# A decode trunk on one core: four cache copies move from the dilated stage to the compressed stage, and the long ones lose their interleaved cut

## Chip, cores, metric

One Trainium2 chip, one core. The metric is the device time of one execution in microseconds (us).

## The reference

One transformer layer for two request groups that share the weights: a prompt of 512 tokens and 8 sampled requests of 4 tokens with 4096 positions of past. In total 544 token columns, D = 1024, float32.

```
h = RMSNorm(x); z = h @ w_in                       # one projection for all head groups and gates
A  o_cmp (keys summarised by an MLP over 32 rows, stride 16), o_sel (16 chosen blocks), o_win (512)
B  three dilated windows: (128,1), (512,4), (2048,16), merged by their denominators
C  gelu(u) * (tril(W_s) LN(gelu(v)) + b)
m = sum_i sigmoid(g_i) * (o_i @ w_branch_i);  x = x + m @ w_out
x = x + relu(RMSNorm(x) @ w_up)**2 @ w_down;  y = RMSNorm(x)
```

Among the outputs are the key/value caches of the sampled requests after the step: each is the old cache shifted by the 4 new rows, `kv_ext[:, -window:]`. For the third dilated group that is 2048 rows of 1024 numbers (8 MB) for each of 8 requests; the second has 512 rows, the first 128, the sliding window 512 rows of 256. The shift is pure copying from DRAM to DRAM and needs nothing that the kernel computes.

## The kernel before

The program is a row of blocks. Each block gives every engine its own instruction list, and no engine enters the next block before all have left the one before. The blocks that matter here:

- **Stage 1** (L451 to L717): the first norm and 19 weight units of 512 KB each. A unit is 128 partitions by 1024 numbers (4096 bytes for a partition) and is used by 16 matmuls of 272 columns in `t_tile` (L439). Units lie in a ring of 9 slots, `wring`. SyncE (SP) issues the first 9 at once, then one whenever TensorE has let go of the unit that held the slot (`load_units`, L319). So unit u is issued 9 units ahead of its use. After them SP loads `w1`, the weights of the key summary.
- **Stage 2** (L1245 to L1365), "the compressed stage": attention of the prompt, interleaved with the key summary of the sampled requests. Its food is 32 chunks of 1 MB, each made of 8 pages of 128 KB chosen by a page table: `load_chunk` (L1034) issues one DMA for each page, 128 rows of 1024 bytes. A chunk lies in one of three buffers (made out of `wring`), so SP may be three chunks ahead. TensorE first does a bias sum (L1329) and half of the prompt's own summary (L743), then chunk 0, the other half (L743), then chunks 1, 2 and 3, and from there one chunk (L1051) for each of 32 attention blocks. TensorE does all this in one written order: a chunk that is late holds everything behind it.
- **Stage 3** (L1384 to L1490), "the dilated stage": four turns. A turn projects 9 weight units and then does attention on them. SP reloads each slot as soon as its unit is used, for the next turn, about a turn ahead.
- Stage 4 (from L1964) is the attention of the sampled requests, which reads the caches by both SP and GpSimd (POOL) DMA queues. Then come the merge of the branches and the feed-forward network, which are matmuls with weights from the ring. The last block only waits for outputs.

The cache copies are issued by POOL, in a list of 32: 8 of `dil3` (8176 KB each), 8 of `dil2` (2032 KB), 8 of `dil1` (496 KB), 8 of `win` (508 KB). `bulk_copies(pool, n)` (L301) issues the next n of the list. Before every copy of even number it waits until all issued so far have landed, so at most two are in flight. Copies 0 to 4 are issued in stage 1, after the constants and the page table have landed; copies 5 to 31 in stage 3.

In a copy the leading dimension, 16, picks the DMA engine. For `dil3` the view is cut as `(m a n) -> a m n` with m = 73: engine a takes 73 separate runs of 1792 numbers (7168 bytes), which alternate with the runs of the other engines. For the others m is 1: one unbroken run for each engine.

Of the kernel before, what the change touches and what calls it, by code (L numbers as in the profile page):

```python
# [26 lines left out]
S = 4  # L27
# [229 lines left out]
def trunk(nc, t):  # L257

    ctx = ExitStack()
    with ctx:  # L260
# [28 lines left out]
        def ring_slot(wr, u):  # L289
            return wr[:, u % RING, :]  # L290
# [10 lines left out]
        def bulk_copies(eng, n):  # L301

            for name, b in bulk[sent["n"]:sent["n"] + n]:
                src, dst = t["cache_" + name], t["new_" + name]
                w, c = src.shape[1], src.shape[2]
                n_el = (w - S) * c
                if sent["n"] and sent["n"] % 2 == 0:
                    eng.wait_ge(sm["bulk_done"], 16 * sent["n"])

                m = 73 if name == "dil3" else 1  # L310
                eng.dma_start(  # L311
                    dst[b, 0:w - S, :].rearrange("w c -> (w c)").rearrange(
                        "(m a n) -> a m n", a=16, m=m),
                    src[b, S:w, :].rearrange("w c -> (w c)").rearrange(
                        "(m a n) -> a m n", a=16, m=m),
                ).then_inc(sm["bulk_done"], 16)
                sent["n"] += 1

        def load_units(sp, wr, u0, n):  # L319

            for u in range(u0, u0 + n):
                if u >= RING:
                    sp.wait_ge(sm["w_used"], u - RING + 1)
                sp.dma_start(ring_slot(wr, u), t["w"][u]).then_inc(w_landed[u % RING], 16)
# [126 lines left out]
        with nc.Block() as block:  # L451
            @block.sync
            def _(sp):
                sp.dma_start(con[:, 0:C_HEAD], t["con"][:, 0:C_HEAD]).then_inc(sm["const_landed"], 16)
                sp.dma_start(norm_g[:, :, :], t["norm_g"]).then_inc(sm["const_landed"], 16)
                for k in range(KD):
                    sp.dma_start(xT[:, k, :], t["xT"][:, k, :]).then_inc(x_landed[k], 16)
                load_units(sp, wr, 0, RING)
                sp.dma_start(con[:, C_HEAD:], t["con"][:, C_HEAD:]).then_inc(s_sgl, 16)
                sp.dma_start(row[:, :], t["row"]).then_inc(s_sgl, 16)  # L460
                sp.dma_start(ln_gb[:, 0, :], t["ln_g"].to_broadcast([P, 512])
                             ).then_inc(s_sgl, 16)
                sp.dma_start(ln_gb[:, 1, :], t["ln_b"].to_broadcast([P, 512])
                             ).then_inc(s_sgl, 16)
                sp.dma_start(wsT[:, :, :], t["wsT"]).then_inc(s_sgl, 16)
                sp.dma_start(ws4[:, :, :], t["ws4"]).then_inc(s_sgl, 16)
                sp.dma_start(bs[:, :, :], t["bs"]).then_inc(s_sgl, 16)
                sp.dma_start(half[:, :], t["half"]).then_inc(s_sgl, 16)
                sp.dma_start(pt[:, :], t["page_table"]).then_inc(s_sgl, 16)
                load_units(sp, wr, RING, U_DIL - RING)  # L470

                sp.dma_start(w1[:, :, :, :], t["w1"]).then_inc(s_cw, 16)
                sp.dma_start(w2[:, :, :], t["w2"]).then_inc(s_cw, 16)
                sp.dma_start(pe_t[:, :, :], t["pe_t"]).then_inc(s_cw, 16)
                sp.dma_start(b1[:, :], t["b1"]).then_inc(s_cw, 16)

                sp.wait_ge(s_t_read, 14)
                sp.wait_ge(s_t_readS, 10)
                sp.dma_start(t["kvT"], kvT[:, :, :]).then_inc(sm["out_done"], 16)
                sp.dma_start(t["kvS"], kvS[:, :, :]).then_inc(sm["out_done"], 16)  # L480

                sp.wait_ge(s_gate, 1)
                for i in range(24):
                    g, r, c = i // 12, i // 3 % 4, i % 3
                    sp.dma_start(t["scr_gate"][:, g, :, r:r + 1, c].rearrange("b s o -> o b s"),
                                 gate_t[i:i + 1, SEQ:NT].rearrange("o (b s) -> o b s", s=S),
                                 allow_slow_non_contiguous=True).then_inc(s_scr, 16)
                sp.wait_ge(s_tr_read, 3)
                sp.dma_start(t["scr_v"], newn[:, 0:2, :]).then_inc(s_scr, 16)
                for i in range(2):  # L490
                    for b in range(B):
                        sp.dma_start(t["new_win"][b, 512 - S:512, P * i:P * i + P],
                                     newn[S * b:S * b + S, 2 + i, :]).then_inc(sm["store_done"], 16)
                sp.wait_ge(s_scr, 16 * 25)
                sp.dma_start(bgate[:, :, :], t["scr_gate"].rearrange(
                    "(t j) g s r c -> (j g s r) t c", t=2)).then_inc(s_rows, 16)
                sp.wait_ge(s_v_ready, NI + 1)
                sp.dma_start(t["sgu_v"], vn[0:NS, NI, :]).then_inc(sm["out_done"], 16)
                sp.wait_ge(s_rows, 16)

            @block.gpsimd
            def _(pool):

                pool.wait_ge(s_sgl, 16 * 9)
                bulk_copies(pool, 5)

            @block.scalar
            def _(act):
# [525 lines left out]
        def load_chunk(sp, c):  # L1034
            b, q = c // 4, c % 4
            if c >= 3:
                sp.wait_ge(s_x, c - 2)
            for i, page in enumerate(page_numbers(mybir.EngineType.SP, b * PAGES + 8 * q, 8)):
                sp.dma_start(cxb[c % 3][:, 256 * i:256 * i + 256],
                             t["cmp_pages"][bass.ds(page, 1), :, :].rearrange("o p n -> (o p) n")  # L1040
                             ).then_inc(s_xl[c % 3], 16)
# [203 lines left out]
        with nc.Block() as block:  # L1245
            @block.sync
            def _(sp):
                for c in range(CHUNKS):
                    load_chunk(sp, c)
                sp.wait_ge(s_x, CHUNKS)  # L1250
                load_units(sp, wr, U_DIL, RING)

            @block.scalar
            def _(act):
# [129 lines left out]
        with nc.Block() as block:  # L1384
# [28 lines left out]
            @block.gpsimd  # L1413
            def _(pool):
                bulk_copies(pool, len(bulk) - sent["n"])
# [1041 lines left out]
```

## Time and profile before

| | |
|---|---|
| median of 3 runs | 2205.29 us (2202.71 to 2210.73) |
| profiled execution: its own time | 2202.71 us |
| its span in the trace | 2201.0 us |
| TensorE matmul busy | 1996.7 us, 91% |
| mean granted TensorE clock | 0.92 |
| DMA moved | 308.92 MB, mean 140 GB/s |
| copies and other POOL transfers (q0) | 24000 packets, 129.62 MB |
| SP transfers (q1) | 116330 packets, 178.06 MB |

The span is the execution as the profiler saw it; the time is the device's, 1.7 us more. Stage borders, read from the first instructions of the stages: stage 1 from 0 to 203 us, stage 2 to 615 us, stage 3 to about 1100 us. In the packet counts a copy's descriptors and its semaphore writes are packets of their own (16 semaphore writes for each DMA), and a packet is counted in the stretch in which it starts.

### The profile page before, as it was taken

The numbers are of one execution on the slowest core, as the hardware profiler recorded it, in microseconds if no ns is written. First come the engines' busy times: TensorE is split into PE (matmuls) and PEld (weight loads), VectorE is DVE, ScalarE is ACT, GpSimd is POOL, SyncE is SP. The second block draws the span as 40 slices with busy tenths as digits, with TensorE's granted clock in tenths as the row PEclk, the third lists the DMA queues.
The fourth block names the chain that finished last, engine by engine and source line by source line (L and its number), as shares of the span: only waits on it lengthen the run. The fifth ranks groups of instructions, "written<-read, shape, count | busy, mean of one in ns | idle before, by whom it ended". The sixth has DMA issues, their size and how long they took to land. (4 is left out here: it accounts for less than half of the span.)

```text
span 2201.0 us, 28805 instructions
## 1 busy us (share of the span) xinstructions
PE 1996.7 (91%) x10842; PEld 1571.7 (71%) x10842; DVE 480.1 (22%) x1241; ACT 340.1 (15%) x894; POOL 174.9 (8%) x312
## 2 busy tenths in 40 slices
PE   6999999999899999999854666999997999999997
PEld 3786988988776777768611235787776888878886
DVE  3311144434503122140523300100112010100001
ACT  3200133333402112030301210000001000000000
POOL 0000000000000010000066761000000000000000
PEclk8996999999998988979766678999999999999999
DMA  9996233332279860200089997112111121222211
GB/s 318 337 325 201 79 95 97 94 90 87 106 248 345 306 244 19 96 1 0 31 303 309 311 328 277 67 57 86 67 38 77 58 76 67 76 67 69 75 48 41
DMA packets 140425, 308.92 MB, mean 140 GB/s; under 512 B 18661, under 2 KB 85544, under 8 KB 138794
## 3 DMA queue, kind: packets, MB, share of 16 engines
q1 hardware_dynamic: 116330, 178.06, 23.9%
q0 software_dynamic: 24000, 129.62, 17.1%
q8 instruction: 57, 0.93, 0.2%
q14 instruction: 38, 0.31, 0.0%
HBM read 296.89 MB, written 102.57 MB: 181 GB/s over the span
## 5 line engine op out<-in xcount | busy, mean ns | idle before, releaser
L1051 PE MATMUL bank<-wring,w 128*128 128x128 f32 x2048 | 244.2, 278 | 0.0
L1051 PEld LDWEIGHTS bank<-wring,w 128*128 128x128 f32 x2048 | 236.2, 194 | 4.7 <-issue 4.6
L444 PE MATMUL bank<-hT,wring 128*128 128x272 f32 (+1 forms) x816 | 195.8, 393 | 4.2 <-ACT obT L938 2.7
L447 PE MATMUL bank<-hT,wring 128*128 128x272 f32 (+1 forms) x816 | 195.3, 392 | 0.0
L444 PEld LDWEIGHTS bank<-hT,wring 128*128 128x128 f32 (+1 forms) x816 | 153.2, 188 | 39.1 <-issue 6.4
L447 PEld LDWEIGHTS bank<-hT,wring 128*128 128x128 f32 (+1 forms) x816 | 153.6, 188 | 33.4
L1619 POOL DMA_DIRECT2D ring<-in_sel_pages x256 | 139.6, 546 | 359.7 <-issue 317.9
L2347 PE MATMUL bank<-aT,wring 128*128 128x272 f32 x512 | 159.2, 393 | 1.7 <-DVE aT L2303 1.7
L2351 PE MATMUL bank<-aT,wring 128*128 128x272 f32 x512 | 159.1, 392 | 0.0
L2330 PE MATMUL bank<-hT,wring 128*128 128x272 f32 x512 | 125.0, 398 | 10.7 <-DVE hT L435 10.7
L2333 PE MATMUL bank<-hT,wring 128*128 128x272 f32 x512 | 122.6, 392 | 0.0
L2330 PEld LDWEIGHTS bank<-hT,wring 128*128 128x128 f32 x512 | 98.8, 193 | 31.9 <-issue 11.1
L2347 PEld LDWEIGHTS bank<-aT,wring 128*128 128x128 f32 x512 | 97.2, 190 | 22.1 <-issue 2.1
L2333 PEld LDWEIGHTS bank<-hT,wring 128*128 128x128 f32 x512 | 97.3, 190 | 20.1
L2351 PEld LDWEIGHTS bank<-aT,wring 128*128 128x128 f32 x512 | 97.3, 190 | 20.1
L2206 PE MATMUL bank<-hT,wring 128*128 128x272 f32 x384 | 94.1, 399 | 9.0 <-DVE gm L2171 5.3
L2206 PEld LDWEIGHTS bank<-hT,wring 128*128 128x128 f32 x384 | 73.9, 193 | 25.7 <-issue 6.6
L2209 PE MATMUL bank<-hT,wring 128*128 128x272 f32 x384 | 91.9, 392 | 0.0
L2209 PEld LDWEIGHTS bank<-hT,wring 128*128 128x128 f32 x384 | 73.0, 190 | 15.0
L1437 DVE COPY dq<-bank 128x240 f32<-128x240 f32 x36 | 14.7, 408 | 289.8 <-PE bank L447 289.8
L311 POOL DMA_DIRECT2D out_new_dil<-in_cache_dil x24 | 14.4, 605 | 780.3 <-POOLq L1245 458.7
L2303 DVE TENSOR_TENSOR aT<-rl 128x544 f32 x32 | 23.2, 725 | 216.2 <-ACT rl L2288 216.2
(301 smaller groups left out, 2234.4 us busy)
## 6 DMA issues: line engine op xcount, KB each, us to landing
wring<-in_w SPq DMA_DIRECT2D x163, 512.0 KB, 3.3
out_new_dil<-in_cache_dil POOLq DMA_DIRECT2D x8, 8176.0 KB, 35.4
wring<-in_cmp_pages SPq DMA_DIRECT2D x256, 128.0 KB, 2.1
ring<-in_sel_pages POOLq DMA_DIRECT2D x256, 64.0 KB, 4.0
ring<-in_sel_pages SPq DMA_DIRECT2D x256, 64.0 KB, 3.9
out_new_dil<-in_cache_dil POOLq DMA_DIRECT2D x8, 2032.0 KB, 11.8
ring<-in_dil_k SPq DMA_DIRECT2D x9, 1024.0 KB, 8.0
ring<-in_dil_k POOLq DMA_DIRECT2D x9, 1024.0 KB, 7.4
```

The lines of the kernel that those rows point to most:

```text
L444: pe.matmul(banks[n % 2][0:m, 0:HT], w[:, k * P:k * P + m], hT[:, k, 0:HT], start=(k == 0), stop=(k == KD - 1))
L447: last = pe.matmul(banks[2 + n % 2][0:m, 0:HT], w[:, k * P:k * P + m], hT[:, k, HT:NT], start=(k == 0), stop=(k == KD - 1))
L1051: last = pe.matmul(banks[5 + c % 2][:, P * part:P * part + P].rearrange("p (g a s) -> p g a s", g=G, s=8), w1[:, kv, 8 * hf + jj, :], x[:, ...
L1437: dve.tensor_copy(dq[:, n, HT:SEQ], banks[2 + n % 2][:, 0:SEQ - HT])
L1619: eng.dma_start(slot[:, j, P * i:P * i + P], t["sel_pages"][bass.ds(page, 1), :, P * kv:P * kv + P].rearrange("o p n -> (o p) n")).then_in ...
L2206: pe.matmul(banks[n % 2][:, 0:HT], w[:, k * P:k * P + P], hT[:, k, 0:HT], start=(k == 0), stop=(k == KD - 1))
L2209: last = pe.matmul(banks[2 if n % 2 == 0 else 7][:, 0:HT], w[:, k * P:k * P + P], hT[:, k, HT:NT], start=(k == 0), stop=(k == KD - 1))
L2303: dve.tensor_tensor(aT[:, bass.ds(j * 8 + n, 1), :].rearrange("p o q -> p (o q)"), rl[:, n % 2, :], rl[:, n % 2, :], ALU.mult).then_inc(s_ ...
L2330: pe.matmul(banks[n % 2][:, 0:HT], w[:, k * P:k * P + P], hT[:, k, 0:HT], start=(k == 0), stop=(k == KD - 1))
L2333: last = pe.matmul(banks[2 + n % 2][:, 0:HT], w[:, k * P:k * P + P], hT[:, k, HT:NT], start=(k == 0), stop=(k == KD - 1))
L2347: mm = pe.matmul(banks[3 + n][:, 0:HT], w[:, k * P:k * P + P], aT[:, kk, 0:HT], start=(kk == 0), stop=(kk == 31))
L2351: last = pe.matmul(banks[5 + n][:, 0:HT], w[:, k * P:k * P + P], aT[:, kk, HT:NT], start=(kk == 0), stop=(kk == 31))
```

## The change

The copies of `dil3` are no longer cut in 73 interleaved runs: every copy is now `(a n) -> a n`, so each DMA engine takes one unbroken run of 130816 numbers (523264 bytes) of a `dil3` copy. Stage 1 issues 4 copies instead of 5. Stage 2, where POOL had no instructions, gets a POOL list that issues the next 4 (numbers 4 to 7, the last of `dil3`). Stage 3 issues what is left, 24 copies instead of 27. The waits before even numbers stay.

```diff
@@ bulk_copies
-
-                m = 73 if name == "dil3" else 1
                 eng.dma_start(
-                    dst[b, 0:w - S, :].rearrange("w c -> (w c)").rearrange(
-                        "(m a n) -> a m n", a=16, m=m),
-                    src[b, S:w, :].rearrange("w c -> (w c)").rearrange(
-                        "(m a n) -> a m n", a=16, m=m),
+                    dst[b, 0:w - S, :].rearrange("w c -> (w c)").rearrange("(a n) -> a n", a=16),
+                    src[b, S:w, :].rearrange("w c -> (w c)").rearrange("(a n) -> a n", a=16),
                 ).then_inc(sm["bulk_done"], 16)
@@ stage 1, gpsimd
                 pool.wait_ge(s_sgl, 16 * 9)
-                bulk_copies(pool, 5)
+                bulk_copies(pool, 4)
@@ stage 2
                 load_units(sp, wr, U_DIL, RING)
+
+            @block.gpsimd
+            def _(pool):
+                bulk_copies(pool, 4)
```

## Rows read from the trace of the kernel before

**Rows 1.** Page, busy shares in 40 slices of 55 us.
```profile
PE   6999999999899999999854666999997999999997
PEclk8996999999998988979766678999999999999999
DMA  9996233332279860200089997112111121222211
```

**Rows 2.** Windows: width, busy us of PE, PEld, DVE, ACT, POOL, granted clock, DMA share, GB/s.
```profile
60.00:94.00 34.00, 34.00 (x140) 25.32 (x139) 11.76 (x22) 9.53 (x23) 0.00 (x0) 1.00 0.95 353
94.00:156.00 62.00, 62.00 (x272) 51.42 (x271) 15.70 (x47) 6.68 (x15) 1.60 (x2) 1.00 0.95 331
203.00:615.00 412.00, 401.06 (x3048) 359.80 (x3048) 157.82 (x561) 125.01 (x420) 0.00 (x0) 0.95 0.31 94
615.00:823.00 208.00, 196.56 (x853) 152.91 (x853) 48.70 (x124) 29.63 (x69) 14.09 (x27) 0.90 0.87 300
```

**Rows 3.** Timeline of POOL: start, us, line, what, count, idle before and releaser.
```profile
30.91 1.79 POOL L311 DMA_DIRECT2D out_new_dil<-in_cache_dil  x2 [30.32 <-DMA pt<-in_page_table]
94.46 1.60 POOL L311 DMA_DIRECT2D out_new_dil<-in_cache_dil  x2 [61.77 <-DMA out_new_dil<-in_cache_dil]
...
712.78 1.04 POOL L311 DMA_DIRECT2D out_new_dil<-in_cache_dil  x2 [62.71 <-DMA out_new_dil<-in_cache_dil]
727.46 0.99 POOL L311 DMA_DIRECT2D out_new_dil<-in_cache_dil  x2 [13.64 <-DMA out_new_dil<-in_cache_dil]
```

**Rows 4.** DMA by queue from 664 to 667 us: packets, MB, share of 16 engines.
```profile
q0 software_dynamic: 102, 0.73, 64.0%
q1 hardware_dynamic: 104, 0.43, 36.6%
```

**Rows 5.** DMA from 713 to 727 us, a pair of dil2 copies and nothing else.
```profile
q0 software_dynamic: 96, 4.16, 87.1%
```

**Rows 6.** DMA from 752 to 756 and from 756 to 758 us, the next copies beside weight units.
```profile
q0 software_dynamic: 21, 1.04, 82.6%
q1 hardware_dynamic: 32, 0.13, 9.9%
...
q1 hardware_dynamic: 167, 0.62, 90.5%
q0 software_dynamic: 11, 0.00, 0.3%
```

**Rows 7.** DMA from 760 to 770 us; the unit issued at 760.7 us, to landing.
```profile
q0 software_dynamic: 64, 3.12, 89.9%
q1 hardware_dynamic: 33, 0.14, 4.4%
...
DMA to landing us min/median/max: 14.8/14.8/14.8
```

**Rows 8.** Timeline of SP in stages 1 and 2, and of PE at the first unit tile.
```profile
59.70 49.67 SPq L324 DMA_DIRECT2D wring<-in_w  x10
...
203.93 351.25 SPq L1039 DMA_DIRECT2D wring<-in_cmp_pages  x256
...
64.75 3.93 PE L444 MATMUL bank<-hT,wring 128*128 128x272 f32 x16
72.19 3.83 PE L444 MATMUL bank<-hT,wring 128*128 128x272 f32 x16
```

**Rows 9.** DMA from 205 to 221 us, the first three chunks, copies all landed.
```profile
q1 hardware_dynamic: 3449, 3.14, 65.0%
```

**Rows 10.** Timeline of PE at the start of stage 2.
```profile
217.22 7.06 PE L743 MATMUL bank<-cxp,w 128*128 128x64 f32 x32 [0.40 <-DVEq L1299]
224.08 8.69 PE L1051 MATMUL bank<-wring,w 128*128 128x128 f32 x64
232.60 3.68 PE L743 MATMUL bank<-cxp,w 128*128 128x64 f32 x32
236.12 14.51 PE L1051 MATMUL bank<-wring,w 128*128 128x128 f32 x128
```

**Rows 11.** Windows after PE's idle stretch that ended at 28.0 us.
```profile
28.00:29.00 1.00, 1.00 (x2) 0.48 (x3) 0.00 (x0) 0.00 (x0) 0.00 (x0) 0.50 0.98 397
32.00:33.00 1.00, 1.00 (x3) 0.38 (x2) 0.00 (x0) 0.00 (x0) 0.69 (x1) 0.86 0.56 108
```

**Rows 12.** Timeline of SP: weight reloads of three turns in stage 3.
```profile
623.55 59.04 SPq L1392 DMA_DIRECT2D wring<-in_w  x9
746.10 59.02 SPq L1392 DMA_DIRECT2D wring<-in_w  x9
868.68 59.02 SPq L1392 DMA_DIRECT2D wring<-in_w  x9
```

## The prediction

> **What bounds the kernel now.** I read the page's slices first [rows 1]: TensorE (PE) is busy nearly everywhere, while the DMA engines are full only while copies run in stages 1 and 3, and in stage 4. The windows make that exact [rows 2]: in stage 1 PE has no gap from 60 to 156 us although the DMA engines are 95% busy, and in stage 2 it is busy 401 of 412 us with DMA at 31%, 94 GB/s. So the copies are hidden today, and stage 2 looks as if it had DMA time to spare. Whether it has depends on how two DMA queues share an engine, which the mean share doesn't show. The views to read for that are the packets by queue [rows 4 to 7]. For the slack of the loads I read the timelines of SP and PE [rows 8, 10], and for the end of each pair of copies POOL's own timeline [rows 3].
>
> **How the queues share.** Beside a dil3 copy in 7168-byte runs, in 3 us q0 (copies) started 102 packets and q1 (SP's loads) 104 [rows 4]: one for one. Beside dil2 copies, whose packets are 65024 bytes, it is again one for one, and now that is ruinous. A pair of dil2 copies is 64 data packets and 32 semaphore writes; 87.1% of 14 us x 16 engines / 64 gives 3.05 us for one packet [rows 5]. From 752 to 756 us q1 starts 32 packets of 4096 bytes, two for each engine; when the pair is through it starts 167 in 2 us [rows 6]. From 760 to 770 us it is 48 data packets of q0 and about 32 of q1 [rows 7], and a 512 KB unit needs 14.8 us. It was never worse only because a dil2 pair is over after 4 packets for each engine.
>
> **Stage 1: weight units late.** A unit is 8 data packets and a semaphore write for each engine, 9. One weight packet is 0.099 x 4 x 16 / 32 = 0.20 us [rows 6], so a copy packet with its weight packet is 3.27 us; alone, the queue starts 167 / 16 / 2 = 5.2 packets a us for each engine. Pair 0/1 is issued at 30.9 us [rows 3], its packets start 1.4 us later and are alone until 61 us, as SP issues units only from 59.7 us [rows 8]: 9.3 packets. The other 6.7 x 3.27 = 22 us end at 83 us. By then 7 weight packets; the pause gives 13; together 20, so units 9 and 10 are there. Pair 2/3 runs from 85.3 to 137.6 us with 16 more: unit 11 at 108 us, unit 12 at 137.6 us. PE takes one unit each 7.33 us from 64.75 us on, beginning with unit 4 [rows 8], so it wants unit 9 at 101, unit 11 at 116 and unit 12 at 123.5 us. Stall: 14 us. The units behind come within 2 us each once the copies are out. After its idle stretch before 28 us PE ran at a granted clock of 0.50 (1.2 GHz) until about 32.5 us [rows 11]; 4.5 us at half speed lose 2 us. **Stage 1: +16 us.** That the fifth copy leaves the stage gives nothing: PE has no DMA wait there to remove. Bounds: 0 (packets half as long, or more small ones let through), 25 (the pause serves nothing, unit 11 is then the late one: 139.5 - 116.2 = 23, and the clock).
>
> **Stage 2: chunks late.** Let b be the stage's start, 203.0 us before. POOL's first two copies go out at once, packets from b+1.9 us; SP's first page is issued at b+0.9 [rows 8] and its packets come at the same time, so nothing gets ahead. A page is 9 packets for each engine (3449 / 24 / 16), a chunk 72; one takes 0.65 x 16 x 16 / 3449 = 0.048 us [rows 9]. Pair 4/5: 16 x 3.12 = 50 us, to b+51.8, with 16 page packets; pause of 2.5 us: 52; sum 68 of the 72 of chunk 0. Pair 6/7 runs from b+54.3 to b+104.2: chunk 0 lands after 4 more at b+67, and 12 packets of chunk 1 with it. The other 60 take 2.9 us when the copies are out: chunk 1 is there at b+107.6. PE wanted chunk 0 at 224.08 = b+21 and chunk 1 at 236.12 = b+33.1 [rows 10]. As its order is fixed, the later wait decides: 107.6 - 33.1 = 74.5 us. Queued behind it are all 32 attention blocks, and ACT and DVE wait for PE. Chunks 2 and 3 follow by b+115, in time. PE restarts cold once more than before: 2 us. **Stage 2: +76.5 us.** Bounds: 72 with packets half as long (32 trickled packets for each pair leave 28 at b+104.2), 80 if the pause serves nothing. Even 5 page packets for each copy packet would help little: chunk 2 would then be the late one, by about 67 us. The stall goes only if some 20 pass for each of them, as 72 packets are due in 351.25 / 32 = 11 us [rows 8].
>
> The Trainium skill, "DMA: Bandwidth & Descriptors", section "Queues, rings and completion order", says that a DMA engine goes round the queues that have work, and drains a whole packet of typically 9 to 17 descriptors from one before it turns to the next. The turning is what the rows show, but there a weight unit's 8 runs were let through one at a time beside dil2 copies [rows 6, 7], not together. By that rule a unit or page would pass whole, once for each whole copy: the stage 1 stall would be 11 us, and chunk 0 would come only after pair 6/7, some 9 us more in stage 2; the sum would be about 6 us above mine.
>
> **Stage 3: nothing back.** Three dil3 copies, the ones from 615 to 713 us, are gone. But the turns start 122.55 and 122.58 us apart, the first beside copies at 87% DMA, the second almost without them [rows 2, 12]. So copies cost this stage nothing, and taking them out gives nothing. The dil2 copies now come in the first turn; each reload has most of a turn to land. The cover is lost only if the reloads took over 60 us. 9 units are 81 packets for each engine, and dil2 to win have 32 long or half-long packets with 12 pauses between; that fits into about 110 us from the stage's start, when the second turn begins at about 123.
>
> **Sum.** The profiled execution took 2202.71 us (span 2201.0, 1.7 around it). 2202.7 + 16 + 76.5 = 2295 us. The median of the runs shown is 2.6 us above that execution, inside its scatter.
>
> **The rivals.**
> - *Stage 2 alone pays* (chance 0.22): the weight units' lead of nine covers stage 1, because runs are cut in shorter packets or more small packets slip in between. With packets half as long, unit 12 needs 36 packets and has 20 at 85.3 us, the rest at 1.7 us each: 112 us, in time. 2202.7 + 72 + 2 = 2277 us. For: single packets landed irregularly [rows 7]. Against: dil2's two packets are 65024 bytes.
> - *More than I count* (0.14): pauses that serve nothing or pages that pass more slowly. 25 + 80 + 2 = 107: 2310 us.
> - *Hidden after all* (0.08), the other side: the engines share by bytes or let many small packets pass, and the loads get their 94 of 330 GB/s. The mean share of 0.31 in stage 2 [rows 2] speaks for it, rows 6 and 7 against. It decides from the point where a 1 MB chunk beside a copy lands in under 11 us: 2203 to 2206 us. The change then does only what it says: move DMA work.
> - *Faster* (0.03): stage 3 gains something from its empty queues, against rows 12; 2190 us at best, about the 11 us that PE is idle there from 615 to 823 us [rows 2].
>
> **How the numbers follow.** Both stages as counted: 0.53, 2295 us. The range runs from below the stage 2 case to above the "more" case: 2260 to 2325 us; outside lie the 0.11 of the last two and tails of about 0.08. A measurement of this kernel can tell about 0.5% (11 us) from no change. Slower by more than that: 0.89; within: 0.08; faster: 0.03.
>
> **What would show it.** q0 has about 15700 packets instead of 24000 (8 x 1168 become 8 x 128). POOL issues copies at about 31, 85, b+0.5, b+53. PE has one wait of about 14 us on wring<-in_w near 123 us, and in stage 2 waits on wring<-in_cmp_pages of about 46 us before chunk 0 and 28 us before chunk 1 (67 - 21; 107.6 - 67 - 12.4). Chunks from the fourth on run as before, and stage 3 keeps its 122.6 us turns. Wrong would be: chunk 0 in time beside a running copy; shorter packets; a gain in stage 3.

## The result, and the profile after

| | before | after |
|---|---|---|
| median of the runs | 2205.89 us (2202.71 to 2210.73, 4 runs) | 2294.4 us (2286.85 to 2300.76, 4 runs) |
| profiled execution | 2202.71 us, span 2201.0 | 2284.5 us, span 2282.8 |
| mean granted clock | 0.92 | 0.907 |

The ratio is 1.0398, 95% interval 1.0359 to 1.0436: slower by 88.5 us in the medians, 81.8 us between the two profiled executions. The forecast was 2295 us.

The page's slices of the changed kernel, here 57 us each. Two dents in TensorE's row, in the fifth and sixth slice (228 to 342 us), are new against [rows 1]. In these two slices the DMA engines are now busy 90% and 60%, where [rows 1] has 20% and 30%.

```profile
PE   6998249999989999999975555999999799999997
DMA  9964962333327711020029999412110222122111
```

Windows over the same stretches as [rows 2], stages 2 and 3 moved with their new borders. The columns are those of [rows 2].

```profile
60.00:94.00 34.00, 34.00 (x144) 26.77 (x143) 10.80 (x21) 10.16 (x26) 1.03 (x2) 1.00 1.03 372
94.00:156.00 62.00, 60.38 (x264) 49.79 (x263) 14.74 (x46) 5.42 (x11) 0.00 (x0) 1.00 0.88 305
202.00:692.00 490.00, 403.88 (x3042) 362.69 (x3043) 157.77 (x561) 124.58 (x419) 2.25 (x4) 0.88 0.46 148
692.00:902.00 210.00, 197.86 (x861) 153.50 (x859) 49.02 (x125) 30.55 (x70) 11.68 (x24) 0.90 0.50 180
```

Stage 2 is the whole loss: PE is busy 404 us in it, against 401 before, but the stage lasts 78 us longer by these rounded borders (79.8 by its first instructions, see below). Stage 1 lost 1.6 us of PE time, stage 3 nothing.

The longest waits of PE from 50 to 700 us (line, released by: us in total, times, longest). Two waits for pages stand where there was none.

```profile
PE bank L1047 <- DMA wring<-in_cmp_pages: 75.9, 2, 40.4
PE bank L1154 <- DVE att L1234: 8.3, 4, 3.3
PE bank L1329 <- PEq L447: 2.5, 1, 2.5
PE bank L440 <- DMA wring<-in_w: 1.6, 1, 1.6
```

Timeline of POOL, against [rows 3]: the first two pairs in stage 1, the next two in stage 2, then stage 3.

```profile
31.11 1.21 POOL L309 DMA_DIRECT2D out_new_dil<-in_cache_dil  x2 [30.53 <-DMA pt<-in_page_table]
86.74 1.03 POOL L309 DMA_DIRECT2D out_new_dil<-in_cache_dil  x2 [54.42 <-DMA out_new_dil<-in_cache_dil]
202.33 1.22 POOL L309 DMA_DIRECT2D out_new_dil<-in_cache_dil  x2 [114.57 <-POOLq L447]
256.68 1.03 POOL L309 DMA_DIRECT2D out_new_dil<-in_cache_dil  x2 [53.13 <-DMA out_new_dil<-in_cache_dil]
694.34 1.00 POOL L309 DMA_DIRECT2D out_new_dil<-in_cache_dil  x2 [436.63 <-POOLq L1241]
```

Timeline of PE at the start of stage 2, against [rows 10]. The stage starts at 201.9 us. Chunk 0 starts 56.8 us into it instead of 21.0, chunk 1 at 110.9 instead of 33.1; after that nothing waits for pages.

```profile
216.10 7.06 PE L739 MATMUL bank<-cxp,w 128*128 128x64 f32 x32 [0.40 <-DVEq L1299]
258.70 10.21 PE L1047 MATMUL bank<-wring,w 128*128 128x128 f32 x64 [35.54 <-DMA wring<-in_cmp_pages]
268.75 3.68 PE L739 MATMUL bank<-cxp,w 128*128 128x64 f32 x32
312.79 15.98 PE L1047 MATMUL bank<-wring,w 128*128 128x128 f32 x128 [40.35 <-DMA wring<-in_cmp_pages]
```

DMA by queue (packets, MB, share of 16 engines) in the changed kernel: first 220 to 235 us, inside the pair of copies 4 and 5, then 254 to 257.5 us, the pause behind it.

```profile
q0 software_dynamic: 84, 4.45, 87.4%
q1 hardware_dynamic: 85, 0.07, 2.3%
...
q1 hardware_dynamic: 1058, 0.96, 87.0%
q0 software_dynamic: 11, 0.00, 0.2%
```

In 15 us the copies started 84 packets and the pages 85: turn by turn, but a turn of the copies is 65408 bytes and one of the pages 1024. SP's queue had 2.3% of the engines' time. In the 3.5 us of the pause it started 1058: twelve times as many in a quarter of the time. The whole program has 15680 packets of q0 instead of 24000: 8320 less, which is 8 copies with 128 data packets instead of 1168.

### The profile page after: what moved, and what is told of

The parts are those of the page before. It is cut to its first block and busy times, and to the rows that moved or that the text cites. A ratio compares the mean times of both kernels' runs of the same rounds, so it can differ in the third digit from the quotient of the medians.

```text
span 2282.8 us, 28805 instructions
## 1 busy us (share of the span) xinstructions
PE 1995.9 (87%) x10842; PEld 1571.8 (69%) x10842; DVE 479.9 (21%) x1241; ACT 340.2 (15%) x894; POOL 173.8 (8%) x312
## 3 DMA queue, kind: packets, MB, share of 16 engines
q0 software_dynamic: 15680, 129.62, 16.3%
## 5 line engine op out<-in xcount | busy, mean ns | idle before, releaser
L1047 PE MATMUL bank<-wring,w 128*128 128x128 f32 x2048 | 247.5, 281 | 75.9 <-DMA wring<-in_cmp_pages 75.9
L2333 PEld LDWEIGHTS bank<-hT,wring 128*128 128x128 f32 x512 | 97.3, 190 | 20.1
L2351 PEld LDWEIGHTS bank<-aT,wring 128*128 128x128 f32 x512 | 97.3, 190 | 20.1
```

Source lines behind the costliest of these rows:

```text
L1047: last = pe.matmul(banks[5 + c % 2][:, P * part:P * part + P].rearrange("p (g a s) -> p g a s", g=G, s=8), w1[:, kv, 8 * hf + jj, :], x[:, ...
L2333: last = pe.matmul(banks[2 + n % 2][:, 0:HT], w[:, k * P:k * P + P], hT[:, k, HT:NT], start=(k == 0), stop=(k == KD - 1))
L2351: last = pe.matmul(banks[5 + n][:, 0:HT], w[:, k * P:k * P + P], aT[:, kk, HT:NT], start=(kk == 0), stop=(kk == 31))
```

## Experiments

Each was timed beside the kernel before on one chip; the ratio is to that. Its median was 2206.47 us beside the first four kernels and 2210.15 us beside the last four. Theory A is the one of the prediction: the queues take turns packet by packet, so a load gets as many packets through as the copy beside it, whatever the lengths. The rivals: only the long runs cost (B); the added DMA work costs by its bytes (C); only the cold start of stage 2 is hurt (D).

### The move with short runs

```diff
-  ... .rearrange("(a n) -> a n", a=16)
+  ... .rearrange("(m a n) -> a m n", a=16, m=73 if name == "dil3" else 1)
```

> The changed kernel's schedule (4 copies in stage 1, 4 in stage 2, 24 in stage 3) with dil3 again in runs of 7168 bytes. Theory A, the two queues take turns packet by packet: a copy packet of 7168 bytes and a page packet of 1024 bytes take about 0.40 us together, so a pair of copies (146 packets for each engine) lets about 146 page packets through, two chunks, where TensorE wants five. Chunk 4, the first one inside the attention blocks, has 360 packets before it and lands some 120 us after the stage's start instead of 61: about 2265 us, a stall of about 60 us in stage 2, none in stage 1. Theory B, only the long runs cost: no stall, 2206 us. Theory C, the added DMA work in stage 2 costs by its bytes, whatever the runs: 2290 us.

Measured: 2260.97 us, ratio 1.0256 (1.0223 to 1.0288). The move alone costs 2.6%, 56 us; the long runs make it 4.0%, another 31 us. B is out. The time is near the 2265 us that theory A gave, but PE's waits for pages are four and 47.1 us in total, where it had about 60. DMA by queue from 210 to 250 us:

```profile
q0 software_dynamic: 1671, 11.86, 86.4%
q1 hardware_dynamic: 1673, 1.52, 14.3%
```

Again one for one, and a turn of both is 40 x 16 / 1672 = 0.38 us; a chunk's 72 packets need 28 us where PE wants one in 11. So short runs of 7168 bytes aren't harmless beside 1024-byte loads either: they are in stage 1, where the loads have 4096-byte packets and a lead of nine units.

### Stage 1 alone

```diff
 # stage 2
-            @block.gpsimd
-            def _(pool):
-                bulk_copies(pool, 4)
```

> Long runs, 4 copies in stage 1, none in stage 2, 28 in stage 3. Theory A: only stage 1 pays, 2 us as in the changed kernel's trace up to 14 us as predicted: 2208 to 2220 us; a second trace of the stage shows which. Stage 3 hides four long copies beside its weight units. Theory B (long runs cost wherever loads run beside them): stage 3 stalls too, 2240 us or more. Theory C: 2206 us.

Measured: 2210.36 us, ratio 1.0016 (0.9990 to 1.0041), 10 runs: no change that can be told from none. PE has no wait for weights in stage 1 at all, though the ten units took a median of 39.4 us to land, 27.2 at least. In stage 3 two pairs of long dil3 copies ran beside the weight reloads, and PE's waits there are the old ones. Long runs cost nothing where the loads are further ahead than the copies last.

### Two copies in stage 2

```diff
 # stage 2
-                bulk_copies(pool, 4)
+                bulk_copies(pool, 2)
```

> Long runs, 4 copies in stage 1, 2 in stage 2, 26 in stage 3. Theory A: chunk 0 lands when the pair is through, 57 us after the stage's start (36 us late), and all later chunks within some 4 us of it, so chunk 1 starts 71 us after the start instead of 33: a stall of 38 us, 2 us of clock and stage 1's part: 2248 to 2260 us. Theory C, cost by bytes: half of the changed kernel's 88 us, 2250 us, the same here; the split between the two waits tells: all of it before chunk 0 by theory A, spread over later chunks by C.

Measured: 2252.8 us, ratio 1.0205 (1.0169 to 1.0241). PE waits for pages once, 35.5 us before chunk 0, as theory A has it; by bytes it would have been spread. This is not all of the profiled execution's 52.9 us: 2.2 lie in stage 1, 36.9 in stage 2, and 13.8 behind the first reload of stage 3, where the traces scatter (see "The sum" below). The timeline of PE:

```profile
205.23 13.79 PE L1329 MATMUL bank<-pe_t,w 128*128 128x1 f32 x64 [3.56 <-PEq L447]
261.98 9.31 PE L1047 MATMUL bank<-wring,w 128*128 128x128 f32 x64 [35.50 <-DMA wring<-in_cmp_pages]
```

### Finer runs

```diff
-  ... .rearrange("(a n) -> a n", a=16)
+  ... .rearrange("(m a n) -> a m n", a=16, m=292 if name == "dil3" else 1)
```

> The changed kernel's schedule with dil3 cut in 292 runs of 1792 bytes for each engine. The bytes and the schedule are those of the changed kernel. Theory A: a copy packet of about 0.12 us and a page packet of 0.05 us take turns, a chunk's 72 packets land in about 12 us, close to the 11 us in which TensorE wants one: 2206 to 2225 us. Theory C, cost by bytes or by DRAM bandwidth: 2290 us or more, as short runs copy no faster.

Measured: 2236.11 us, ratio 1.0131 (1.0097 to 1.0164). The direction is theory A's: same bytes, same schedule, and two thirds of the loss gone, which rules out C. The size missed, because the packets aren't the runs. DMA by queue from 228 to 240 us:

```profile
q0 software_dynamic: 648, 3.34, 84.0%
q1 hardware_dynamic: 650, 0.59, 15.8%
```

A copy packet carries 5.2 KB: three runs of 1792 bytes travel as one. The whole program has 27200 packets of q0, which is 8 copies with 98 data packets for each engine, and 292 / 3 is 97.3. A turn of both is 12 x 16 / 649 = 0.30 us and a chunk takes 21 us, not 12. PE waits for chunk 0 (5.1 us), chunk 1 (8.5 us) and chunk 2 (9.8 us), 23.4 us in total. With the packet length as the trace has it, the three kernels fall in line: packets of 65408, 7168 and 5376 bytes, waits for pages of 75.9, 47.1 and 23.4 us. Unlooked for: POOL, which issued such a pair at once before, here spent 35.8 and 33.9 us between the two copies of its second and fourth pair, with no event that released it. So fewer of these copies overlapped, and part of the improvement may be that; how much, no run separates.

### No pause between pairs

```diff
-                if sent["n"] and sent["n"] % 2 == 0:
+                if sent["n"] in (4, 8) or sent["n"] > 8 and sent["n"] % 2 == 0:
```

> The changed kernel without the waits between copies 0 to 3 and between 4 to 7: four copies in flight, no pause between pairs. Theory A with pauses that feed the loads (some 45 weight packets for each engine in stage 1, about 100 page packets in stage 2): without them unit 10 is 11 to 14 us late and unit 11 some 9 us more, so stage 1 stalls by about 22 us; in stage 2 chunk 0 lands only when all four copies are out, 104 us after the start instead of 21: 84 us; with the clock about 110 us, 2316 us. Theory A with pauses that don't matter: 2294 us, as the changed kernel.

Measured: 2328.59 us, ratio 1.0528 (1.0489 to 1.0566), the slowest of all. PE waits twice for weights in stage 1 and once, for all of it, in stage 2:

```profile
PE bank L1047 <- DMA wring<-in_cmp_pages: 89.5, 1, 89.5
PE bank L440 <- DMA wring<-in_w: 26.2, 2, 14.4
```

Both stalls are somewhat over the 22 and 84 us stated. The pauses are worth 1.3%, 29 us (ratio 1.0528 against 1.0398). That four copies are in flight instead of two changes nothing in the turns: from 240 to 300 us q0 started 329 packets and q1 329. Without the pauses stage 1 has the kind of stall that the prediction gave it with them, so the pause is what fed the weight units, and it fed more than the 13 packets counted for it.

### One copy at a time

```diff
-                if sent["n"] and sent["n"] % 2 == 0:
+                if sent["n"] and (sent["n"] <= 8 or sent["n"] % 2 == 0):
```

> The changed kernel, but each of copies 1 to 8 waits for the one before: one in flight, twice the pauses, the same bytes in the same long runs. Theory A with pauses that feed: chunk 0 lands 29 us after the start of stage 2 (8 late), chunk 1 at 58 (25 late), chunk 2 at 88 (48 late), chunk 4 at 117 (56 late); nothing in stage 1; about 2264 us. Theory A with pauses that don't matter, or cost by bytes: 2294 us or, as the copies take longer in all, more.

Measured: 2269.78 us, ratio 1.0276 (1.0248 to 1.0304). The same bytes in the same long runs, in more time (the four are issued 28.8, 30.6 and 29.9 us apart), and yet 1.2%, 27 us, better than the changed kernel: pauses feed. While a copy runs the turns are again one for one (65 packets of q0 and 65 of q1 from 210 to 225 us). PE's waits in stage 2 come about one behind each copy and add up to 10, 27, 41 and 55 us, against 8, 25, 48 and 56 stated (start, us, and the wait before it):

```profile
233.16 8.80 PE L1047 MATMUL bank<-wring,w 128*128 128x128 f32 x64 [10.11 <-DMA wring<-in_cmp_pages]
262.40 16.65 PE L1047 MATMUL bank<-wring,w 128*128 128x128 f32 x128 [16.93 <-DMA wring<-in_cmp_pages]
294.10 9.03 PE L1047 MATMUL bank<-wring,w 128*128 128x128 f32 x64 [14.47 <-DMA wring<-in_cmp_pages]
322.46 6.58 PE L1047 MATMUL bank<-wring,w 128*128 128x128 f32 x32 [13.45 <-DMA wring<-in_cmp_pages]
```

### Copies paced by what TensorE has used

```diff
 # stage 2
-                bulk_copies(pool, 4)
+                for k in range(4):
+                    pool.wait_ge(s_x, 6 * k + 6)
+                    bulk_copies(pool, 1)
```

> The changed kernel, but stage 2 issues its four long copies one by one, when TensorE has finished 6, 12, 18 and 24 chunks. The bytes, the runs and the stage are those of the changed kernel. Theory A: two chunks are in their buffers when a copy starts and cover 22 us; the third is being issued just then and lands when the copy is out, 30 us after: 7 to 8 us late for each copy, with 2 us of clock: 2230 to 2245 us. Theory C, cost by bytes or bandwidth: 2290 us. Theory D, only the cold start of the stage is hurt: 2206 to 2210 us.

Measured: 2246.01 us, ratio 1.0165 (1.0123 to 1.0207), a microsecond above the stated 2230 to 2245; it is 36 us above the kernel before. C is out again: the four copies lie in stage 2 with all their bytes, for 1.65% instead of 3.98%. D is out too, as no copy is near the start. PE has four waits for pages, 23.8 us in total, the longest 6.2. Stage 2 is 35.8 us longer in this trace, and the rest of that is a lower clock: from 203 to 652 us PE is busy 412.9 us at a granted clock of 0.91, where the kernel before needs 401.1 us at 0.95 [rows 2]. Two of the waits:

```profile
317.87 5.42 PE L1047 MATMUL bank<-wring,w 128*128 128x128 f32 x32 [6.23 <-DMA wring<-in_cmp_pages]
394.65 6.24 PE L1047 MATMUL bank<-wring,w 128*128 128x128 f32 x32 [5.53 <-DMA wring<-in_cmp_pages]
```

### Copies paced by what has landed

```diff
 # stage 2
-                bulk_copies(pool, 4)
+                for c in (8, 14, 20, 26):
+                    pool.wait_ge(s_xl[c % 3], 128 * (c // 3 + 1))
+                    bulk_copies(pool, 1)
```

> As the paced kernel, but each copy waits until a chunk has landed (8, 14, 20 and 26), so three chunks are ahead of TensorE when it starts, one of them in use. Theory A: about 3 us late for each copy and a little clock, 2206 to 2225 us, clearly below the paced kernel. Theory C: 2290 us. Theory D: as the paced kernel, 2206 to 2210 us.

Measured: 2220.81 us, ratio 1.0051 (1.0031 to 1.0071), 10 runs. Waiting for one more landed chunk takes the waits for pages from 23.8 to 5.3 us:

```profile
PE bank L1047 <- DMA wring<-in_cmp_pages: 5.3, 3, 3.2
```

Stage 2 is 10.6 us longer in this trace: the waits, and 5.8 us more of busy time (406.8 us from 203 to 624 us, granted clock 0.94). The profiled execution, 2212.36 us, is the fastest of the ten. The same four long copies, in the same stage, now cost 11 us instead of 88. None of the kernels beat the one before, and nothing points to one that would: the copies are hidden there already.

## Why the prediction was right, and where it was not

**How the queues share: right.** One for one, shown with copy packets of 65408, 7168 and 5376 bytes, with one, two and four copies in flight. The split of a long run into 8 packets holds too (8 x 128 in the count of q0). The rule of the Trainium skill that the prediction weighed ("DMA: Bandwidth & Descriptors", "Queues, rings and completion order") holds in its first half, that an engine goes round the queues with work. In its second half the traces differ: the 8 rows of a page didn't pass as one drained packet, they passed one for each copy packet, 85 beside 84. The time alone could not tell this, as the two ways lie some 6 us apart in the prediction; the packet counts do. The copies' own packets did gather short runs, three of 1792 bytes.

**Stage 1, +16 us: wrong in size.** Measured: 1.6 us of waiting in the changed kernel's trace, none to 2.1 us in the four traces of other kernels with the same long pairs in stage 1 (stage 1 alone, two copies in stage 2, and both paced ones), and the kernel with stage 1 alone is within 0.5% of before. The term that was mis-sized is the pause between two pairs: I gave it 2.5 us and 13 weight packets for each engine. The trace of the changed kernel from 86 to 90 us, when pair 2/3 had been issued (86.74 us) and none of its data had started:

```profile
q1 hardware_dynamic: 454, 1.65, 101.7%
q0 software_dynamic: 1, 0.00, 0.0%
```

The first pair's last data packet starts between 82 and 82.5 us, the second pair's first between 90.4 and 90.6. From 82 to 90.5 us the loads passed 748 packets, 47 for each engine, five units instead of one and a half. The 2.5 us came from dil2 pairs with next to no load beside them [rows 5]. The traces show two parts that are longer here. First, the 16 engines are not done with a long copy together: the semaphore writes of the last copy of the pair, which POOL waits for, start over 4 us (82.5 to 86.5 us), against 1.5 us behind a dil2 pair (725.5 to 727 us, before), and meanwhile the loads' packets rise from 62 to 110 a us (83 to 87 us), as the engines that are done serve the loads alone. Second, the next data comes 3.7 to 3.9 us after the issue at 86.74 us, against 1.2 to 1.5 us in [rows 5]. A backlog in SP's queue is not enough to explain the second part: in the kernel before, beside weight units, data came 1.0 to 1.2 us after the issue at 757.51 us. Its cause stays open. Taking the pause away brought 26.2 us of waiting, near the 22 stated for that: the count of turns was sound, the pause was not.

**Stage 2, +76.5 us: right.** The stage is 79.8 us longer (its start moved from 203.0 to 201.9 us, the first reload of stage 3 from 623.6 to 702.3 us). Of that, chunk 1 came 77.8 us late against 74.5 predicted. Chunk 0 came at 56.8 us and not at 67. The pause was again longer than the 2.5 us and 52 packets counted: from 253 to 258 us q1 started 1308 packets, 82 for each engine. That was enough for all of chunk 0, but not for the 72 packets of chunk 1 as well, so the end hardly moved, and the waits fell 35.5 and 40.4 us instead of 46 and 28. The later one decided, as said. One bound was too low: the stall doesn't go when some 20 page packets pass for each copy packet, as that count leaves out their own time. With 72 x (3.07 / n + 0.048) = 11 us, n is 29.

**Clock: right.** After the wait for chunk 1 the granted clock was 0.50 (1.2 GHz) from 312 to 314 us, 0.55 from 314 to 316, and 1.00 (2.4 GHz) from 316 to 318; chunks 1 and 2 took 15.98 us against 14.51 [rows 10]. PE restarted cold before chunk 0 too (10.21 us against 8.69), but that lay inside the wait for chunk 1.

**Stage 3, nothing back: right.** The prediction misread one of its rows: copies are issued in the kernel before until 820.80 us, so the second turn is not almost without them (DMA share 0.51 from 746 to 869 us). The third is, at 0.14, and it takes 122.32 us (from SP's store at L1398 at 928.04 us to the next at 1050.36 us), so the conclusion stands. After the change the turns start 122.56 and 122.57 us apart, with 24 copies in the stage instead of 27 and the DMA share of its first 210 us at 0.50 instead of 0.87. Timeline of SP, against [rows 12]:

```profile
702.25 59.04 SPq L1392 DMA_DIRECT2D wring<-in_w  x9
824.81 59.02 SPq L1392 DMA_DIRECT2D wring<-in_w  x9
947.38 59.02 SPq L1392 DMA_DIRECT2D wring<-in_w  x9
```

**The sum** came closer to the median than its parts allow. In the profiled executions the difference is 81.8 us: -1.1 for stage 1, +79.8 for stage 2, and +3.1 from the first reload of stage 3 to the end. Against 92.5 predicted, stage 1 gave 17 us less than its +16, stage 2 3.3 us more, and the rest 3.1 more. The median of the changed kernel lies 10 us above its profiled execution, the fastest of five; what those 10 us are no trace shows. So that 2295 us forecast met a median of 2294.4 us is luck: the missing stall of stage 1 was made up by other terms. The same stretch, from the first reload of stage 3 to the end, takes between 1575.0 and 1591.2 us in the ten traces (1577.5 before), so differences of some 10 us between single executions say little.

**The rivals.** "Hidden after all" is ruled out for this placement; its condition, a chunk landing in under 11 us beside a copy, isn't met even with packets of 5376 bytes. "Stage 2 alone pays" was nearer to the mechanism than the likeliest case (2277 us forecast, and in the profiled execution 2284.5), though for another reason than the one given for it: neither shorter packets nor more loads in a turn, but the pause. What the prediction left untold is how the loss divides: it priced the long runs and the move together, and the short runs showed that 56 of the 88 us come with the move, before any run is made longer.

## What to carry to other kernels

A mean DMA share of 31% doesn't say that there is room for a copy: count the packets of the load and of the copy, because beside a full queue a load gets one packet through for each packet of the other, however small its own is. A long copy is free only where the loads are further ahead than the copy lasts (nine units in stage 1: free; nothing landed at the start of stage 2: 88 us for two pairs; three chunks landed: 11 us for four single copies), so place it by what has landed, one at a time, and not at the start of a stage. And when copies come in groups, the pause between groups is what feeds the loads: the wait that looks like a brake was worth 29 us here.

## What was unexpected of the hardware

- The first data packet of a pair of copies started 3.7 to 3.9 us after the issue in stage 1 (86.74 us, first between 90.4 and 90.6), but 1.3 to 1.6 us after it in stage 2 (256.68 us, first between 258 and 258.25), both with loads waiting in SP's queue; with that queue empty, before, it was 1.2 to 1.5 us (712.78 us, first between 714 and 714.25). In between the loads had the engines to themselves.
- Runs of 1792 bytes travelled three to a packet (5.2 KB by the count); runs of 7168 bytes one to a packet.
- POOL needed 34 to 36 us between two copies of 292 runs for each engine when two earlier ones had just landed, with no wait in the trace to explain it. Not followed up.
